# A decoder block on eight cores: the modulation weights are loaded ahead of x, and the root of the first norm is taken on token columns

## The chip, the cores and the metric

The kernel runs on all 8 cores of one Trainium2 chip. Each core makes 64 of the 512 tokens of the output; the cores don't speak to each other, and each reads its own copy of the weights. The time is that of the slowest core, in microseconds (us). The kernel before takes 445.76 us, the median of 3 runs (445.1 to 445.94).

## The reference

One decoder block over x (512 tokens by 1024 channels), modulated by six vectors that are made of a conditioning vector c; all of it is float32. What matters here is the first norm and what follows at once:

```
mod = silu(c) @ w_ada + b_ada;  shift1, scale1, gate1, ... = split(mod, 6)
h   = x * rsqrt(mean(x*x) + eps) * g_norm1 * (1 + scale1) + shift1
z   = h @ w_in;  xr, gr, q, k, v, fl, mg = split(z)
xr  = causal depthwise convolution of xr, 4 taps   # 1280 channels, 10 tiles of 128
hr  = linear recurrence of xr, gates from xr       # then attention from q, k, v and fl
```

The root `rsqrt(...)` is one number for each token. `g_norm1 * (1 + scale1)` and `shift1` are one number for each channel. After this stage come the attention, two projections merged by gates, an output projection, a gated feed-forward net with a second norm, and a last norm.

## The kernel before

x lies with channels on the partitions: `x_t` is 8 k-tiles of 128 channels by 512 tokens (2 MiB in all). A matmul over 1024 channels is therefore 8 matmuls that add up in one bank of PSUM; the kernel calls such a result a panel. There are 8 banks, used in turn in the order of a list (`panel_order`), and each panel is copied out by ScalarE ("A") or VectorE ("D"). TensorE runs the list from top to bottom, so the list is its order; the other engines' orders are written out by hand, and semaphores tie them together.

Weights come in chunks of 1 MiB into a ring of 9 slots (`w_ring`), in the order of a second list (`STREAM`), all issued by SyncE on one queue. A chunk whose slot was used waits until the last panel that read the slot is done. The stream begins with four chunks of `ada1` (the columns of `w_ada` for scale1, numbers 4 to 7), then `xr` chunk 0 (the weights of xr tiles 0 and 1), four chunks of `ada1` for shift1 (0 to 3), and `xr` chunk 1 (tiles 2 and 3). x itself is loaded before the stream, in four transfers. A second stream of modulation weights (`ada_w`) is issued by GpSimd from the moment that the last of those eight `ada1` chunks is there.

The first stage, on the lines of the profile:

- ScalarE squares x (L581). TensorE sums the squares of each token over the channels with a matrix of ones (panel `ss1`, L1233), which gives the sum on every partition. VectorE makes the mean (L873), ScalarE the root (L585), VectorE its reciprocal and one Newton step on 128x512 (L824 to L827): the tile `rs1`.
- `ada_rows` n (L1249) multiplies c with two chunks of `ada1`; a copy (`acc`, L589 and L870) and `ada` n (L1263) turn the result into columns, and VectorE adds the bias (L860, tile `mod`). Panels 2 and 3 are scale1, panels 0 and 1 are shift1. From panels 2 and 3 comes `gs1` (L878), the gain of each channel.
- VectorE writes `x_t = x_t * gs1 * rs1` (L882), 8 k-tiles. With that TensorE makes xr tiles 0 and 1 (L1301) before shift1 is known; what shift1 adds to them is one number for each channel (panel `shift_xr`, L1318), which ScalarE adds later (L603).
- When shift1 is there, ScalarE and VectorE write `h_t = x_t + shift1` (L594, L890), four k-tiles each, and TensorE makes xr tile 2 and all that follows from `h_t`.

From xr tile 2 on, TensorE goes through ten rounds: a tile of xr, two gate matmuls (L1309), a transposed piece of h. VectorE does the convolution (L907), the recurrence and part of the later modulation sums (L853, L856), ScalarE the sigmoids and exponentials. The last panel of the kernel, `down` (L1530), reads 12 chunks of weights.

Of the kernel before, what the change touches and what calls it, by code (L numbers as in the profile page):

```python
# [27 lines left out]
ACT = mybir.ActivationFunctionType  # L28
# [77 lines left out]
def panel_order():  # L106
# [102 lines left out]
def build_program():  # L209
# [18 lines left out]
    with ctx:  # L228
# [25 lines left out]
        ms1, rs1, newton1 = (at(n, kb, [P, T]) for n, kb in (("ms1", 54.25), ("rs1", 56.25), ("newton1", 58.25)))  # L254
# [69 lines left out]
        small = at("small", 131.5, [P, 304])  # L324
# [33 lines left out]
        x_loaded = [sem(f"x_loaded{n}") for n in range(4)]  # L358
# [14 lines left out]
        xr_shifted = sem("xr_shifted")  # L373
# [202 lines left out]
        def _(ae):  # L576
            ae.wait_ge(vec_loaded, 16)
            ae.activation(csig, vec[:, V_C:V_C + KD], ACT.Sigmoid).then_inc(csig_done, 1)
            for n in range(4):
                ae.wait_ge(x_loaded[n], 16)  # L580
                ae.activation(h_t[:, 2 * n:2 * n + 2], x_t[:, 2 * n:2 * n + 2], ACT.Square).then_inc(sq1_done, 1)  # L581
            ae.wait_ge(lam_step, 1)
            ae.activation(lam_e, lam_a, ACT.Exp).then_inc(lam_exp, 1)
            wait_drained(ae, "ss1", 0)
            ae.activation(rs1[:, :], ms1[:, :], ACT.Sqrt).then_inc(root1, 1)  # L585

            for n in (2, 3):
                b = wait_panel(ae, "ada_rows", n)
                ae.activation(acc[ACC_OF[n]][:, :], ps[:, b, :], ACT.Copy).then_inc(act_drained, 1)  # L589


            wait_drained(ae, "ada", 1)
            for k in range(0, KD, 2):
                ae.activation(h_t[:, k], x_t[:, k], ACT.Identity, bias=mod[:, M_SH1 + k:M_SH1 + k + 1]).then_inc(h_act, 1)  # L594

            def copy_xr(t):
# [4 lines left out]
                if t < XR_EARLY:  # L601
                    wait_drained(ae, "shift_xr", 0)
                    ae.activation(xr[t % 2][:, :], source, ACT.Identity, bias=shift_xr[:, t:t + 1]).then_inc(xr_shifted, 1)  # L603
                    ae.wait_ge(xr_shifted, t + 1)
                    source = xr[t % 2][:, :]
                else:
                    ae.activation(xr[t % 2][:, :], source, ACT.Copy)
# [51 lines left out]
            copy_xr(0)  # L659
            copy_xr(1)  # L660
# [150 lines left out]
        def _(ve):  # L811
# [68 lines left out]
            ve.wait_ge(gs1_done, 1)  # L880
            for k in range(KD):
# [311 lines left out]
        def _(te):  # L1193
# [97 lines left out]
            def run_xr(t):  # L1291
# [280 lines left out]
            run = {"ss1": run_ss1, "ada": run_ada, "ada_rows": run_ada_rows, "xr": run_xr,  # L1572
# [84 lines left out]
```

## Time and profile before

| | us |
|---|---|
| median of 3 runs | 445.76 |
| the profiled execution | 449.25 |
| its span on the slowest core (core 3) | 447.7 |
| the spans of the other cores | 439.0 to 446.7 |
| TensorE busy on core 3 | 418.2 (93%) |
| VectorE busy | 252.8 (56%) |
| ScalarE busy | 171.4 (38%) |
| bytes that the DMA engines moved | 121.19 MB, mean 271 GB/s |

TensorE counts as busy in nine tenths or more of nearly every slice of the span but the first three and the last two. Matmuls are pipelined, so "busy" doesn't mean "at its peak". A float32 matmul is executed in two passes, so a count in the timeline is twice that in the program.

### The profile page before, as it was taken

The numbers are of one execution on the slowest core, as the hardware profiler recorded it, in microseconds if no ns is written. First come the engines' busy times: TensorE is split into PE (matmuls) and PEld (weight loads), VectorE is DVE, ScalarE is ACT, GpSimd is POOL, SyncE is SP. The second block draws the span as 40 slices with busy tenths as digits, with TensorE's granted clock in tenths as the row PEclk, the third lists the DMA queues.
The fourth block names the chain that finished last, engine by engine and source line by source line (L and its number), as shares of the span: only waits on it lengthen the run. The fifth ranks groups of instructions, "written<-read, shape, count | busy, mean of one in ns | idle before, by whom it ended". The sixth has DMA issues, their size and how long they took to land.

```text
span 447.7 us, 6799 instructions; the slowest of 8 cores (439.0 to 447.7 us)
## 1 busy us (share of the span) xinstructions
PE 418.2 (93%) x2302; PEld 283.5 (63%) x2302; DVE 252.8 (56%) x456; ACT 171.4 (38%) x245; POOL 22.6 (5%) x73
## 2 busy tenths in 40 slices
PE   3759999999999999999999999998999999999962
PEld 1223554555458899977679988988988544545320
DVE  0343246799998974787866335465011477676503
ACT  3500144969676672446431012110100558272200
POOL 2321000000000000000010000000000000000000
PEclk9968999999999999999999999999999599999997
DMA  8999999743545989999999665588899489999990
GB/s 197 313 337 329 325 327 330 274 151 137 200 165 196 281 284 285 318 322 341 337 342 320 258 220 173 190 261 269 277 332 311 148 274 310 341 335 340 342 307 29
DMA packets 17549, 121.19 MB, mean 271 GB/s; under 512 B 1955, under 2 KB 2467, under 8 KB 3181
## 3 DMA queue, kind: packets, MB, share of 16 engines
q1 hardware_dynamic: 14061, 95.60, 65.2%
q0 software_dynamic: 3456, 25.17, 16.7%
q8 instruction: 19, 0.31, 0.3%
q14 instruction: 13, 0.11, 0.1%
HBM read 120.50 MB, written 0.26 MB: 270 GB/s over the span
## 4 chain that ended last, share of the span: by engine, by line
PE 86%; DMA 10%; DVE 1%; SPq 1%; issue 1%; ACT 1%; DVEq 0%; ACTq 0%
PE ps L1218 21%; PE ps L1301 16%; PE ps L1426 6%; PE ps L1397 6%; DMA w_late<-w_down 6%; PE ps L1530 5%; DMA w_ring<-w_ada 4%; PE ps L1488 4%; PE ps L1490 4%; PE ps L1489 4%; PE ps L1309 4%; PE ps L1385 3%; PE ps L1263 2%; PE ps L1249 1%; PE ps L1278 1%; PE ps L1275 1%
## 5 line engine op out<-in xcount | busy, mean ns | idle before, releaser
L856 DVE SCALAR_TENSOR_TENSOR acc<-ada_w,c_pad,acc 128x512 f32<-128x512 f32 x84 | 63.0, 750 | 8.4 <-DVE acc L856 0.5
L1301 PE MATMUL ps<-h_t,w_ring 128*128 128x512 f32 x128 | 56.4, 593 | 0.0
L1301 PEld LDWEIGHTS ps<-h_t,w_ring 128*128 128x128 f32 x128 | 23.7, 190 | 26.8 <-issue 26.8
L1218 PEld LDWEIGHTS ps<-h_t,w_ring 128*128 128x128 f32 x288 | 32.6, 192 | 0.5 <-issue 0.5
L1218 PE MATMUL ps<-h_t,w_ring 128*128 128x96 f32 x288 | 32.8, 275 | 0.0
L1397 PE MATMUL ps<-qw,h_t 128*128 128x264 f32 x128 | 29.7, 387 | 0.0
L1426 PE MATMUL ps<-p_t,h_nat 128*128 128x264 f32 x128 | 28.9, 387 | 0.0
L1426 PEld LDWEIGHTS ps<-p_t,h_nat 128*128 128x128 f32 x128 | 24.2, 190 | 4.8 <-issue 0.8
L1490 PE MATMUL ps<-w_lo,h_split 128*66 128x512 f32 x68 | 26.7, 393 | 0.0
L1397 PEld LDWEIGHTS ps<-qw,h_t 128*128 128x128 f32 x128 | 24.0, 190 | 4.1
L442 DVE TENSOR_TENSOR w_lo<-w_ring,gf_hi 128x2048 fp32r<-128x2048 f32 x9 | 20.3, 2289 | 10.5 <-ACT gf_hi L434 10.5
L522 POOL DMA_DIRECT2D ada_w<-w_ada x24 | 13.0, 541 | 262.6 <-DVE acc L856 234.6
L907 DVE SCALAR_TENSOR_TENSOR xc<-xr,vec_sb,xc 128x511 f32<-128x511 f32 (+2 forms) x30 | 22.5, 750 | 3.1
L442 DVE TENSOR_TENSOR w_lo<-w_ring,mg_hi 128x2048 fp32r<-128x2048 f32 x8 | 18.3, 2290 | 5.3 <-ACT mg_hi L434 5.3
L1530 PE MATMUL ps<-w_ring,act 128*64 128x512 f32 x72 | 16.7, 598 | 3.8 <-DMA w_ring<-w_down 3.8
L1488 PE MATMUL ps<-gf_hi,h_split 128*66 128x512 f32 x48 | 19.2, 401 | 0.0
L1309 PE MATMUL ps<-xc,lru_w 128*128 128x512 f32 x40 | 19.0, 596 | 0.0
L1489 PE MATMUL ps<-gf_hi,h_split 128*66 128x512 f32 x48 | 18.9, 393 | 0.0
L434 ACT ACTIVATE gf_hi<-w_ring 128x2048 fp32r<-128x2048 f32 x9 | 16.8, 1904 | 4.6 <-DMA w_ring<-w_gf 4.6
L434 ACT ACTIVATE mg_hi<-w_ring 128x2048 fp32r<-128x2048 f32 x8 | 15.3, 1906 | 8.6 <-PE ps L1490 8.6
L1218 PE MATMUL ps<-yrnn,w_ring 128*128 128x96 f32 x160 | 18.2, 275 | 0.0
L1218 PEld LDWEIGHTS ps<-yrnn,w_ring 128*128 128x128 f32 x160 | 18.1, 192 | 0.1
(230 smaller groups left out, 667.8 us busy)
## 6 DMA issues: line engine op xcount, KB each, us to landing
ada_w<-w_ada POOLq DMA_DIRECT2D x24, 1024.0 KB, 7.8
w_ring<-w_uf SPq DMA_DIRECT2D x9, 1024.0 KB, 9.2
w_ring<-w_gf SPq DMA_DIRECT2D x9, 1024.0 KB, 12.0
w_ring<-w_down SPq DMA_DIRECT2D x9, 1024.0 KB, 23.2
w_ring<-w_ada SPq DMA_DIRECT2D x8, 1024.0 KB, 22.7
w_ring<-w_mg SPq DMA_DIRECT2D x8, 1024.0 KB, 16.1
w_ring<-w_xr SPq DMA_DIRECT2D x5, 1024.0 KB, 34.3
w_ring<-w_gr SPq DMA_DIRECT2D x5, 1024.0 KB, 5.6
```

The source lines that it names most:

```text
L434: eng.activation(hi, raw, ACT.Copy).then_inc(hi_done[name], 1)
L442: eng.tensor_tensor(lo, raw, hi.bitcast(F32), ALU.subtract).then_inc(lo_done[name], 1)
L856: ve.scalar_tensor_tensor(a, w[:, j], c_pad[:, k, 0:1], a, ALU.mult, ALU.add).then_inc(ada_part, 1)
L1218: ins = te.matmul(ps[:, bank, col:col + W], weight(name, tile0 + k), rhs(k), start=k == 0, stop=k == k_tiles - 1)
L1301: ins = te.matmul(ps[:, bank, :], weight("xr", KD * t + k), rhs(k), start=k == 0, stop=k == KD - 1)
L1309: te.matmul(ps[:, bank, :], lru_w[:, 2 * t + which], xc[t % 3][:, :], start=True, stop=True)\
L1397: ins = te.matmul(ps[:, bank, 0:HQ], h_t[:, k, P * kb:P * kb + P], qw[:, k, HQ * half:HQ * half + HQ], start=k == 0, stop=k == KD - 1)
L1426: ins = te.matmul(ps[:, bank, 0:HQ], h_nat[:, kb, P * k:P * k + P], p_t[:, kb, HQ * half:HQ * half + HQ], start=kb == 0, stop=kb == NB - 1)
L1488: te.matmul(ps[0:Q, bank, :], tokens[:, LO, k], hi[:, cols], start=k == 0, stop=False)
L1489: te.matmul(ps[0:Q, bank, :], tokens[:, HI, k], hi[:, cols], start=False, stop=False)
L1490: ins = te.matmul(ps[0:Q, bank, :], tokens[:, HI, k], lo[:, cols], start=False, stop=k == KD - 1)
L1530: ins = te.matmul(ps[HALF * s:HALF * s + OWN, bank, :], tokens(k), w[:, T * (2 * kk + s):T * (2 * kk + s) + T], start=k == 0, stop=k == k_ ...
```

## The change

The order of SyncE's loads: x is no longer in front of the stream but behind its first five chunks (`ada1` 4 to 7 and `xr` 0), and in eight transfers of one k-tile, not in four of two.

The root: TensorE no longer sums squares as its first work. ScalarE squares each k-tile as it lands; VectorE adds the eight squares into one tile; TensorE then takes the sums with four matmuls that put tokens on partitions (4 columns of 128 tokens), in the middle of xr tile 1. Mean, root, reciprocal and Newton step work on 128x4. To bring the result back, VectorE writes it onto the diagonals of four blocks (`rs_diag`) and one matmul with ones (`rs_rows`) spreads it as `rs1`, which ScalarE copies.

xr tiles 0 and 1 are made of `x_t * gs1` alone; VectorE multiplies their result by `rs1` later, on xr (a number for each token goes through the matmul). So `h_t` is written in two steps, `x_t * rs1` and then `+ shift1`.

In TensorE's list, xr tile 1 moves ahead of `ada_rows` 0 and 1, whose copies move from VectorE to ScalarE.

```diff
-    o = [("ss1", 0, "D")]
-    o += [("ada_rows", 2, "A"), ("ada", 2, "D"), ("ada_rows", 3, "A"), ("ada", 3, "D"), ("xr", 0, "A"),
-          ("ada_rows", 0, "D"), ("ada_rows", 1, "D"), ("xr", 1, "A"), ("ada", 0, "D"), ("ada", 1, "D"),
-          ("shift_xr", 0, "D")]
+    o = [("ada_rows", 2, "A"), ("ada", 2, "D"), ("ada_rows", 3, "A"), ("ada", 3, "D"),
+         ("xr", 0, "A"), ("ss1", 0, "D"), ("xr", 1, "A"), ("rs_rows", 0, "A"), ("ada_rows", 0, "A"), ("ada_rows", 1, "A"),
+         ("ada", 0, "D"), ("ada", 1, "D"), ("shift_xr", 0, "D")]
...
-            for n in range(4):
-                sp.dma_start(x_t[:, 2 * n:2 * n + 2], x_in[:, 2 * n:2 * n + 2]).then_inc(x_loaded[n], 16)
             for n, (name, c) in enumerate(STREAM):
+                if n == N_ADA1 + 1:
+                    for k in range(KD):
+                        sp.dma_start(x_t[:, k], x_in[:, k]).then_inc(x_loaded[k], 16)
...
-            b = wait_panel(ve, "ss1", 0)
-            ve.tensor_scalar(ms1[:, :], ps[:, b, :], 1.0 / D, EPS, ALU.mult, ALU.add).then_inc(dve_drained, 1)
-            rsqrt(ms1[:, :], rs1[:, :], newton1[:, :], root1)
...
+            def scale_x(k):
+                ve.wait_ge(sq1_done, k + 1)
+                ve.tensor_scalar(x_t[:, k], x_t[:, k], gs1[:, k:k + 1], None, ALU.mult).then_inc(xg_done, 1)
+            def add_squares(k):
+                ve.wait_ge(sq1_done, k + 1)
+                if k > 1:
+                    ve.wait_ge(ss_step, k - 1)
+                ve.tensor_tensor(h_t[:, 0], h_t[:, 0], h_t[:, k], ALU.add).then_inc(ss_step, 1)
...
+            rsqrt(ms_cols, rs_cols, newton_cols, root1)
+            ve.tensor_tensor(rs_diag[:, :, :], ident[:, :].unsqueeze(1).broadcast_to([P, NB, P]),
+                             rs_cols.unsqueeze(2).broadcast_to([P, NB, P]), ALU.mult).then_inc(diag_done, 1)
+            wait_drained(ve, "rs_rows", 0)
             for k in range(KD):
-                ve.scalar_tensor_tensor(x_t[:, k], x_t[:, k], gs1[:, k:k + 1], rs1[:, :], ALU.mult, ALU.mult)\
-                    .then_inc(xg_done, 1)
-            ada_rows(0)
-            ada_rows(1)
+                ve.tensor_tensor(h_t[:, k], x_t[:, k], rs1[:, :], ALU.mult).then_inc(hx_done, 1)
             ada_bias(0)
             ada_bias(1)
...
+            for t in range(XR_EARLY):
+                wait_drained(ve, "xr", t)
+                ve.tensor_tensor(xr[t % 2][:, :], xr[t % 2][:, :], rs1[:, :], ALU.mult).then_inc(xr_scaled, 1)
...
+            def run_ss1():
+                bank = free_bank("ss1", 0)
+                te.wait_ge(consts, 5)
+                te.wait_ge(ss_step, KD - 1)
+                for kb in range(NB):
+                    ins = te.matmul(ps[:, bank, W * kb:W * kb + W], h_t[:, 0, P * kb:P * kb + P], ones[:, 0:W],
+                                    start=True, stop=True)
+                ins.then_inc(panel_done, 1)
+            def run_rs_rows(_):
+                bank = free_bank("rs_rows", 0)
+                te.wait_ge(diag_done, 1)
+                te.matmul(ps[:, bank, :], ones[:, :], rs_diag[:, :, :], start=True, stop=True).then_inc(panel_done, 1)
...
                     ins = te.matmul(ps[:, bank, :], weight("xr", KD * t + k), rhs(k), start=k == 0, stop=k == KD - 1)
+                    if (t, k) == (1, 3):
+                        run_ss1()
```

TensorE before, from its first matmul to xr tile 2. L1233 is `ss1`, L1249 `ada_rows`, L1263 `ada`, L1301 a tile of xr, L1318 `shift_xr`; a row is a run of like matmuls.

```order
L1233 MATMUL ps<-h_t,ones 128x512 x8
L1249 MATMUL ps<-w_ring_139,c_pad 32x512 x4
L1249 MATMUL ps<-w_ring_140,c_pad 32x512 x4
...
L1263 MATMUL ps<-ones,acc_122 128x96 x4
L1301 MATMUL ps<-x_t_sb,w_ring_143 128x512 x8
L1249 MATMUL ps<-w_ring_144,c_pad 32x512 x4
...
L1249 MATMUL ps<-w_ring_147,c_pad 32x512 x4
L1301 MATMUL ps<-x_t_sb,w_ring_143 128x512 x8
L1263 MATMUL ps<-ones,acc_123 128x96 x4
L1263 MATMUL ps<-ones,acc_122 128x96 x4
L1318 MATMUL ps<-mod,w_ring_143 128x96 x16
L1301 MATMUL ps<-h_t,w_ring_139 128x512 x8
```

The same place now; L1299 is `ada_rows`, L1313 `ada`, L1351 a tile of xr, L1282 the new `ss1`, L1290 `rs_rows`, L1370 `shift_xr`.

```order
L1299 MATMUL ps<-w_ring_138,c_pad 32x512 x4
...
L1313 MATMUL ps<-ones,acc_121 128x96 x4
L1351 MATMUL ps<-x_t_sb,w_ring_142 128x512 x12
L1282 MATMUL ps<-ones,h_t 128x96 x4
L1351 MATMUL ps<-x_t_sb,w_ring_142 128x512 x4
L1290 MATMUL ps<-rs_diag,ones 128x512
L1299 MATMUL ps<-w_ring_143,c_pad 32x512 x4
...
L1299 MATMUL ps<-w_ring_146,c_pad 32x512 x4
L1313 MATMUL ps<-ones,acc_122 128x96 x4
L1313 MATMUL ps<-ones,acc_121 128x96 x4
L1370 MATMUL ps<-mod,w_ring_142 128x96 x16
L1351 MATMUL ps<-h_t,w_ring_138 128x512 x8
```

The eight matmuls on squares are gone from the front; xr tiles 0 and 1 stand together, with the four small matmuls of `ss1` in the second of them; `ada_rows` 0 and 1 stand behind both.

VectorE before, from the mean of squares to the addition of shift1; L860 is the bias of an `ada` panel, L882 the scaling of x.

```order
L873 TENSOR_SCALAR ms_63<-ps 128x512
L824 RECIPROCAL rs_64<-rs_64 128x512
...
L860 TENSOR_TENSOR mod<-ps,vec_sb 128x4 x2
L878 SCALAR_TENSOR_TENSOR small<-mod,vec_sb 128x8
L882 SCALAR_TENSOR_TENSOR x_t_sb<-x_t_sb,small,rs_64 128x512 x8
L870 COPY acc_123<-ps 128x512
L870 COPY acc_122<-ps 128x512
L860 TENSOR_TENSOR mod<-ps,vec_sb 128x4 x2
L890 TENSOR_SCALAR h_t<-x_t_sb,mod 128x512 x4
```

The same place now; L893 scales x by gs1, L900 adds squares, L917 writes x times the root, L879 is the bias.

```order
L879 TENSOR_TENSOR mod<-ps,vec_sb 128x4 x2
L887 SCALAR_TENSOR_TENSOR small<-mod,vec_sb 128x8
L893 TENSOR_SCALAR x_t_sb<-x_t_sb,small 128x512 x2
L900 TENSOR_TENSOR h_t<-h_t 128x512
...
L893 TENSOR_SCALAR x_t_sb<-x_t_sb,small 128x512 x2
L900 TENSOR_TENSOR h_t<-h_t 128x512 x4
L910 TENSOR_SCALAR small<-ps 128x4
...
L913 TENSOR_TENSOR rs_diag<-ident,small 128x512
L917 TENSOR_TENSOR h_t<-x_t_sb,rs_64 128x512 x8
L879 TENSOR_TENSOR mod<-ps,vec_sb 128x4 x2
L923 TENSOR_SCALAR h_t<-h_t,mod 128x512 x4
```

The second pair of L879 rows, the bias of shift1, stands behind the eight multiplications of L917, which stood ahead of xr tile 0 before (as L882).

## Rows read from the trace of the kernel before

**Rows 1.** Chain of waits, core 3: start us, us, what.

```profile
6.28 20.03 DMA w_ring<-w_ada
...
413.04 24.64 DMA w_late<-w_down
```

**Rows 2.** Timeline, TensorE, core 3: start, us, engine, line, op, count [idle before].

```profile
7.48 9.66 PE L1233 MATMUL ps<-h_t,ones 128*128 128x512 f32 x16 [7.48 <-ACT h_t L581]
...
29.23 2.00 PE L1263 MATMUL ps<-ones,acc 128*128 128x96 f32 x8 [0.86 <-ACT acc L589]
32.79 8.87 PE L1301 MATMUL ps<-x_t_sb,w_ring 128*128 128x512 f32 x16 [1.56 <-DVE x_t_sb L882]
41.59 3.64 PE L1249 MATMUL ps<-w_ring,c_pad 128*32 128x512 f32 x32
45.16 7.13 PE L1301 MATMUL ps<-x_t_sb,w_ring 128*128 128x512 f32 x16
52.13 1.92 PE L1263 MATMUL ps<-ones,acc 128*128 128x96 f32 x16
54.47 3.78 PE L1318 MATMUL ps<-mod,w_ring 128*128 128x96 f32 x32 [0.42 <-DVE mod L860]
```

**Rows 3.** Who waited for whom, TensorE from 58 us: us, times, longest.

```profile
PE ps L1530 <- DMA w_ring<-w_down: 3.8, 3, 1.9
```

**Rows 4.** Stretches, core 3: busy of each engine, PEclk, DMA share, GB/s.

```profile
25.00:30.00 5.00, 2.70 (x12) 1.03 (x12) 0.85 (x2) 0.60 (x1) 0.73 (x2) 0.61 1.00 329
30.00:35.00 5.00, 3.44 (x9) 2.16 (x9) 3.44 (x7) 0.00 (x0) 0.00 (x0) 0.50 1.01 360
...
90.00:100.00 10.00, 10.00 (x33) 4.94 (x32) 9.36 (x20) 6.03 (x10) 0.53 (x1) 1.00 0.43 137
```

**Rows 5.** Stretches of the x loads and of the next chunks, core 3.

```profile
3.40:13.20 9.80, 5.72 (x8) 2.29 (x9) 0.34 (x2) 4.66 (x5) 0.26 (x2) 1.00 0.97 257
13.20:29.80 16.60, 10.67 (x53) 3.76 (x52) 6.67 (x8) 5.66 (x7) 5.97 (x22) 0.89 1.00 322
```

**Rows 6.** DMA issues, core 3: count, KB each, us to landing.

```profile
vec_sb<-vec SPq DMA_DIRECT2D x1, 146.0 KB, 2.3
...
w_ring<-w_xr SPq DMA_DIRECT2D x1, 1024.0 KB, 22.7
...
w_ring<-w_xr SPq DMA_DIRECT2D x1, 1024.0 KB, 24.2
```

**Rows 7.** Timeline, SyncE's issues, core 3.

```profile
7.10 0.58 SPq L477 DMA_DIRECT2D w_ring<-w_xr  x1
...
21.22 0.33 SPq L477 DMA_DIRECT2D w_ring<-w_xr  x1
```

**Rows 8.** Timeline, GpSimd, core 3.

```profile
42.88 1.32 POOL L522 DMA_DIRECT2D ada_w<-w_ada  x2 [16.99 <-DMA w_ring<-w_ada]
```

**Rows 9.** Timeline, VectorE to 70 us, core 3.

```profile
25.09 0.69 DVE L827 SCALAR_TENSOR_TENSOR rs<-newton,rs 128x512 f32<-128x512 f32 x1
...
31.89 5.39 DVE L882 SCALAR_TENSOR_TENSOR x_t_sb<-x_t_sb,small,rs 128x512 f32<-128x512 f32 x8
...
54.43 1.67 DVE L890 TENSOR_SCALAR h_t<-x_t_sb,mod 128x512 f32<-128x512 f32 x4
```

**Rows 10.** Timeline, ScalarE, core 3.

```profile
13.26 1.06 ACT L581 ACTIVATE h_t<-x_t_sb 128x1024 f32<-128x1024 f32 x1 [0.72 <-DMA x_t_sb<-x_t]
```

**Rows 11.** Timeline, TensorE, core 4.

```profile
27.97 1.10 PE L1263 MATMUL ps<-ones,acc 128*128 128x96 f32 x8 [0.86 <-ACT acc L589]
30.64 8.66 PE L1301 MATMUL ps<-x_t_sb,w_ring 128*128 128x512 f32 x16 [1.56 <-DVE x_t_sb L882]
```

**Rows 12.** Timeline, TensorE, core 1.

```profile
32.46 10.16 PE L1301 MATMUL ps<-x_t_sb,w_ring 128*128 128x512 f32 x16 [1.56 <-DVE x_t_sb L882]
```

**Rows 13.** Timeline, VectorE from 58 us, core 3.

```profile
73.60 0.69 DVE L925 TENSOR_TENSOR ig<-ig,xc 128x512 f32<-128x512 f32 x1
74.21 0.48 DVE L853 TENSOR_SCALAR acc<-ada_w,c_pad 128x512 f32<-128x512 f32 x1
```

More of the change, by code:

```diff
@@ L252, in build_program @@
         ev = [at(f"ev{n}", 62.25 + 2 * n, [P, T]) for n in range(2)]
-        ms1, rs1, newton1 = (at(n, kb, [P, T]) for n, kb in (("ms1", 54.25), ("rs1", 56.25), ("newton1", 58.25)))
+        rs_diag, rs1 = at("rs_diag", 54.25, [P, NB, P]), at("rs1", 56.25, [P, T])
         qw = at("qw", 32.25, [P, KD, H * Q])
@@ L323, in build_program @@
         mod = at("mod", 131, [P, KD + W])
-        small = at("small", 131.5, [P, 304])
+        small = at("small", 131.5, [P, 316])
         row_const = at("row_const", 205.75, [8, T])
@@ L338, in cols @@
             taken += n
-            assert taken <= 304
+            assert taken <= 316
             return small[0:rows, taken - n:taken]
         shift_xr = cols(XR_EARLY)
+        ms_cols, rs_cols, newton_cols = (cols(NB) for _ in range(3))
         csig, gs1, gs2 = (cols(KD) for _ in range(3))
@@ L357, in build_program @@
         ada_loaded = [sem(f"ada_loaded{n}") for n in range(ADA_RING)]
-        x_loaded = [sem(f"x_loaded{n}") for n in range(4)]
+        x_loaded = [sem(f"x_loaded{n}") for n in range(KD)]
         vec_loaded, fgate_loaded, lru_loaded = sem("vec_loaded"), sem("fgate_loaded"), sem("lru_loaded")
@@ L578, in _ @@
             ae.activation(csig, vec[:, V_C:V_C + KD], ACT.Sigmoid).then_inc(csig_done, 1)
-            for n in range(4):
-                ae.wait_ge(x_loaded[n], 16)
-                ae.activation(h_t[:, 2 * n:2 * n + 2], x_t[:, 2 * n:2 * n + 2], ACT.Square).then_inc(sq1_done, 1)
             ae.wait_ge(lam_step, 1)
             ae.activation(lam_e, lam_a, ACT.Exp).then_inc(lam_exp, 1)
-            wait_drained(ae, "ss1", 0)
-            ae.activation(rs1[:, :], ms1[:, :], ACT.Sqrt).then_inc(root1, 1)
+            ae.wait_ge(consts, 3)
+            ae.activation(rs3, ones[:, 0:1], ACT.Sqrt)
             for n in (2, 3):
@@ L589, in _, with copy_out, start_xc, shift_early @@
                 ae.activation(acc[ACC_OF[n]][:, :], ps[:, b, :], ACT.Copy).then_inc(act_drained, 1)
+            for k in range(KD):
+                ae.wait_ge(x_loaded[k], 16)
+                ae.activation(h_t[:, k], x_t[:, k], ACT.Square).then_inc(sq1_done, 1)
+            def copy_out(name, i, tile):
+                b = wait_panel(ae, name, i)
+                ae.activation(tile[:, :], ps[:, b, :], ACT.Copy).then_inc(act_drained, 1)
+            copy_out("xr", 0, xr[0])
+            wait_drained(ae, "ss1", 0)
+            ae.activation(rs_cols, ms_cols, ACT.Sqrt).then_inc(root1, 1)
+            copy_out("xr", 1, xr[1])
+            copy_out("rs_rows", 0, rs1)
+            copy_out("ada_rows", 0, acc[ACC_OF[0]])
+            ae.wait_ge(panel_done, PANEL_NO["ada", 3] + 1)
+            copy_out("ada_rows", 1, acc[ACC_OF[1]])
             wait_drained(ae, "ada", 1)
             for k in range(0, KD, 2):
-                ae.activation(h_t[:, k], x_t[:, k], ACT.Identity, bias=mod[:, M_SH1 + k:M_SH1 + k + 1]).then_inc(h_act, 1)
+                ae.wait_ge(hx_done, k + 1)
+                ae.activation(h_t[:, k], h_t[:, k], ACT.Identity, bias=mod[:, M_SH1 + k:M_SH1 + k + 1]).then_inc(h_act, 1)
+            def start_xc(t, source, done):
+                col = V_CW + (CW - 1) * NR + t
+                ae.activation(xc[t % 3][:, :], source, ACT.Identity, scale=vec[:, col:col + 1],
+                              bias=vec[:, V_CB + t:V_CB + t + 1]).then_inc(done, 1)
+            def shift_early(t):
+                ae.wait_ge(xr_scaled, t + 1)
+                wait_drained(ae, "shift_xr", 0)
+                own_xr = xr[t % 2][:, :]
+                ae.activation(own_xr, own_xr, ACT.Identity, bias=shift_xr[:, t:t + 1]).then_inc(xr_shifted, 1)
+                ae.wait_ge(xr_shifted, t + 1)
+                start_xc(t, own_xr, xc_started)
             def copy_xr(t):
@@ L600, in copy_xr @@
                 source = ps[:, b, :]
[L601 to L607, printed above, removed]
+                ae.activation(xr[t % 2][:, :], source, ACT.Copy)
                 if t >= 3:
@@ L611, in copy_xr @@
                     ae.wait_ge(panel_done, PANEL_NO["gate_i", t - 3] + 1)
-                col = V_CW + (CW - 1) * NR + t
-                ae.activation(xc[t % 3][:, :], source, ACT.Identity, scale=vec[:, col:col + 1],
-                              bias=vec[:, V_CB + t:V_CB + t + 1]).then_inc(act_drained, 1)
+                start_xc(t, source, act_drained)
             def sigmoids(t):
@@ L657, in copy_q @@
                     .then_inc(act_drained, 1)
-            copy_xr(0)
-            copy_xr(1)
+            shift_early(0)
+            shift_early(1)
             for t in range(NR):
@@ L1570, in run_ss3 @@
                 te.matmul(ps[:, bank, 0:1], pair[:, :], sum3, start=True, stop=True).then_inc(panel_done, 1)
-            run = {"ss1": run_ss1, "ada": run_ada, "ada_rows": run_ada_rows, "xr": run_xr,
+            run = {"ss1": lambda _: None, "rs_rows": run_rs_rows, "ada": run_ada, "ada_rows": run_ada_rows, "xr": run_xr,
                    "gate_r": lambda t: run_gate(0, t), "gate_i": lambda t: run_gate(1, t), "fl_rows": run_fl_rows, "fl": run_fl, "shift_xr": run_shift_xr,
```

32 lines of the change are left out of this document (20 added, 12 removed).

## The prediction, made before the changed kernel ran

> **What bounds the kernel now.** I read the chain of waits first. Core 3, the slowest, hangs on two DMA stretches and on TensorE in between: 20.03 us from 6.28 us on until the eighth MiB-sized piece, the last `ada1` chunk for scale1, has landed at 26.3 us, and 24.64 us for weights of `down` at the end [rows 1]. Then the timeline of TensorE: from 32.79 us it goes without a real pause through xr tile 0, `ada_rows`, xr tile 1, `ada` and `shift_xr`, which ends, and xr tile 2 begins, at 54.47 + 3.78 = 58.25 us [rows 2]. Then its waits after 58 us: the largest in total is 3.8 us, for w_down [rows 3]. So whatever brings xr tile 2 forward should bring the end forward, if loads and VectorE follow. The question is a single number: when does `shift_xr` start, now 54.47 us?
>
> Before, the start is a DMA sum. x (2 MiB) and four chunks lie ahead of scale1. x has landed at 13.2 us, for ScalarE squares its last quarter at 13.26 after a wait for it [rows 10]; `xr` chunk 0 lands at 7.10 + 22.7 = 29.8 us, `xr` chunk 1 at 21.22 + 24.2 = 45.4 us; the last `ada1` chunk at 42.7 us or so, for GpSimd waits for it and issues at 42.88 [rows 6 to 8].
>
> **The change part by part.**
>
> *The loads.* The bytes up to the last `ada1` chunk are the same, so 42.7 us stays; only scale1 comes earlier, by what 2 MiB cost. At the 322 GB/s of the chunks that is 2.097 / 0.322 = 6.5 us; the x loads themselves took 13.2 - 3.4 = 9.8 us (vec before them had landed at 3.4), a stretch at 257 GB/s [rows 5, 10]. Is the slow opening a property of x or of whatever comes first? I take the second, since the opening is slow while the queue is filled from nothing, and count 6.5 us; 9.8 stays as the other end. Scale1 is then complete at 26.3 - 6.5 = 19.8 us, and the first scaling of x, 31.89 - 26.3 = 5.59 us behind it (second half of `ada_rows`, copy, `ada`, bias, `gs1`) [rows 1, 9], at 25.4 us.
>
> *x itself.* `xr` chunk 0 lands at 29.8 - 6.5 = 23.3 us, and x behind it. Transfers of 256 KB with 2-KB rows don't occur in the trace. The near rows: 6.5 us at the rate of the chunks, 9.8 us at that of x in 512-KB transfers [rows 5]; far off, eight transfers that don't overlap, each at least the 2.3 us of vec, 18.4 us [rows 6]. I take 8 us, between the two near ones: k-tile 0 at 24.3, k-tile 7 at 31.3 us. A square costs 1.06 / 2 = 0.53 us [rows 10], so k-tile 0 is squared at about 25.0: just hidden behind `gs1`. SyncE needs 0.58 us for the issue of a chunk [rows 7]; eight issues of x behind that one, at no more than this, are done by about 12 us, long before they matter.
>
> The Trainium skill (DMA: Bandwidth & Descriptors, section Bandwidth) speaks against this part: transfers should be at least 1 MiB to reach 75% of the peak rate. By that x in eighths of 2 MiB would come slower than the 6.5 us, towards the far bound. The trace agrees only a little: 257 against 322 GB/s for half-size transfers in the opening.
>
> *xr tile 0.* It starts one scaling later, 1.67 / 4 = 0.42 us [rows 9], plus 0.14 us to TensorE: 26.0 us (32.79 before). TensorE's clock: granted 0.61 and 0.50 of full between 25 and 35 us [rows 4], i.e. at the lower level, after the long run on squares (9.66 us from 7.48) and then bursts of 1 to 2 us; during xr tile 0 it came back [rows 2]. The changed order has no squares, only bursts, so I count the lower level at 26.0 too. With the clock full the tile takes 7.13 us [rows 2]; on the cores it took 8.66 to 10.16 us, 8.87 on core 3 [rows 2, 11, 12]. I take 9.4, the middle: end at 35.4 us. k-tile 7 (31.3 + 0.53 + 0.42, with handovers 32.5) comes in time. VectorE does 8 scalings of 0.42 and 3 additions before k-tile 7, and 4 additions behind it by 0.69 and a handover of 0.1: squares summed at about 35.8 us.
>
> The Trainium skill (TensorE: Matmul & The Clock Gate, section on HAM oscillation) has the rule that matmul bursts divided by waits for DMA each begin at the lower clock. The trace agrees: core 3's `ada` between two waits took 2.00 us, the same one on core 4 1.10 [rows 2, 11]. By the rule the 9.4 us stand; without it the tile would take 7.13 and the kernel 2.3 us less.
>
> *xr tile 1 and the root.* Half of the tile, 3.55 us, ends at 39.0; the sums are there since 35.8, so nothing waits. Four small matmuls cost half of the two `ada` panels, 1.92 / 2, about 0.9 us [rows 2]; the second half ends at 43.4. Beside it, from 39.9: mean, root, reciprocal, Newton step on 128x4 (seven handovers with instructions of 0.2 us, some 1.7 us) and the diagonal, 0.7 us: ready at 42.4, hidden with 1 us to spare. `rs_rows` is one matmul like those of a tile, 7.13 / 8 = 0.9 us: 44.3 us. The old root on 128x512 was hidden behind scale1, so dropping it returns nothing by itself: it was ready at 25.8 us, `gs1` only at 31.8 [rows 9].
>
> *Two branches behind it.* TensorE: `ada_rows` 0 and 1, 3.6 us to 47.9 (their last chunk is there since 42.7), copy with handover 0.86, `ada` 1 0.9: 49.7 us. ScalarE and VectorE: `rs1` copied with handover, 0.86 [rows 2], 45.15; then eight multiplications of 128x512. Two tensors in float32 follow each other by 74.21 - 73.60 = 0.61 us [rows 13]; 8 x 0.61 + 0.1 = 5.0 us, to 50.1. VectorE's own branch ends last, since the bias of shift1 now stands behind it. This is the price of the change: before, the 5.39 us of scaling lay beside xr tile 0 [rows 9]. Then bias and handover, 0.42 + 0.16: `shift_xr` starts at 50.65 us.
>
> *The sum.* 54.47 - 50.65 = 3.8 us earlier on core 3. There xr tile 0 was short before (8.87 against my 9.4); for cores like core 1 (10.16) the same sum gives 4.6 or more. The slowest core is drawn among such cores, so I take 4.1 us. Of the rest, `xr` chunk 1 (45.4 us) is in time for tile 2 at 54.4; xr tiles 0 and 1 are multiplied by `rs1` (0.7 us each) while `shift_xr` runs (3.78 us), and ScalarE's additions keep their distance to its end. The loads follow, because the DMA queues run empty well before they matter: their busy share falls to 0.43 between 90 and 100 us [rows 4]. The profiled execution takes 449.25 us, with a span of 447.7; it becomes 445.15. It lies 3.5 us above the median, and I take the same 4.1 us from that: 445.76 - 4.1 = **441.7 us**.
>
> **The rivals.**
>
> *A. The slow opening belongs to x.* Then scale1 comes 9.8 us earlier, at 16.5, and the first scaling could begin at 22.1; but x needs 9.8 us from 20.0, so k-tile 7 is ready at 31.1 and tile 0 ends at about 32.2 us, 3.2 earlier than counted. Time: 441.7 - 3.2 = 438.5. For it: 257 against 322 GB/s. Against it: whatever is loaded first also pays for the first descriptors and for eight cores that start at once.
>
> *B. The gain doesn't reach the end.* w_down is on the chain for 24.64 us, TensorE waits 3.8 us for it [rows 1, 3]; if that stream ran at its own pace, TensorE would come earlier and wait longer. Time 445.5. Against it: its loads are issued into slots that TensorE has to free, and the queues are empty in between.
>
> *C. x trickles in: slower than before.* Place: the eight small x transfers behind 5 MiB of weights. If each paid its way alone (18.4 us), k-tile 7 would land at 41.7 and tile 0 end at 41.7 + 0.53 + 0.42 + 0.14 + 0.9 + 0.3, about 44.0, 8.6 us later than counted: 441.7 + 8.6 = 450.3. It decides from the point where tile 0 ends 4.1 us late, at 39.5: k-tile 7 landing at 37.2, x taking 13.9 us. Against it: the stretch of the four x transfers of before moved 257 GB/s, which four that wait for each other would not [rows 5]. The rule of the Trainium skill on small transfers, named above (DMA: Bandwidth & Descriptors, section Bandwidth), leads towards this rival.
>
> *D. The lower clock lasts.* If TensorE stays at the lower level through all of xr tile 0, that takes twice 7.13, 14.2 us in place of 9.4, and all behind it comes 4.8 us later: 446.5 us, no gain. Against it: the clock came back within xr tile 0 on the cores shown, and none took more than 10.16 us [rows 2, 11, 12].
>
> **How the numbers follow.** Forecast 0.63, A 0.17, B 0.08, C 0.06, D 0.06. 0.2% (0.9 us) is about what a measurement can tell from no change. Forecast and A are faster; B is the same; D is split between faster in part, where the clock returns on the way (0.04), same (0.01) and slower (0.01); C is slower. So faster 0.84, same 0.09, slower 0.07. The forecast's own range is 440.0 to 443.5 (multiplications at 0.75 instead of 0.61 us cost 1.1; tile 0 between 8.66 and 10.16 us moves it by 0.75 each way). With A, and part of D and B, it is 438.2 to 444.6.
>
> **What would show it.** The first scaling of x near 25.4 us and xr tile 0 near 26.0; its length 8.7 to 10.2 us, with the granted clock at the lower level at its start; no wait inside xr tile 1; `rs_rows` at once behind it; VectorE's eight multiplications over about 5 us and `shift_xr` waiting for VectorE, near 50.6 us; xr tile 2 near 54.4 us, and from there on the old timeline, moved by about 4 us. The prediction is wrong if k-tiles of x come more than 1.3 us apart, if xr tile 0 waits inside, if a second pause appears before `shift_xr`, or if TensorE's waits for w_down grow by what was won.

## The result and the profile after

The changed kernel takes 441.13 us (median of 4 runs, 440.22 to 442.0) against 445.63 for the kernel before in the same session: a ratio of 0.990, 95% interval 0.9876 to 0.9923. The profiled execution took 441.47 us; its slowest core, core 4, has a span of 439.9, the other cores 436.2 to 438.9. Some executions of several kernels here show a lower granted clock on one die or both and take several per cent longer; the medians and ratios of this document leave them out.

The page of the changed kernel: span, TensorE's busy time, the granted clock in 40 slices, and the shares of the chain that ended last.

```profile
span 439.9 us, 6851 instructions; the slowest of 8 cores (436.2 to 439.9 us)
PE 412.3 (94%) x2296; PEld 280.9 (64%) x2296; DVE 255.5 (58%) x472; ACT 174.7 (40%) x255; POOL 21.6 (5%) x73
PEclk9999999999999999999999999999999699999998
PE 86%; DMA 9%; DVE 2%; issue 1%; ACT 1%; SPq 0%; DVEq 0%; ACTq 0%
```

The chain of waits of core 4 up to xr tile 2 (start, us, what) answers to [rows 1, 2].

```profile
2.91 16.73 DMA w_ring<-w_ada
...
25.91 12.50 PE ps L1351 x24
38.41 0.86 PE ps L1282 x8
39.28 3.46 PE ps L1351 x8
42.74 0.87 PE ps L1290 x2
...
44.40 3.90 DVE h_t L917 x7
...
48.62 0.59 DVE h_t L917
...
49.59 3.78 PE ps L1370 x32
```

The DMA stretch ends at 19.64 us (2.91 + 16.73), on core 3 before at 26.31. Then the chain runs through xr tile 0 and half of tile 1 (the 24), the sums of squares (L1282), the other half, the root's rows (L1290), VectorE's multiplications by the root (L917) and `shift_xr` (L1370) at 49.59 us.

The same on core 4 in the timelines of TensorE, ScalarE and VectorE (start, us, engine, line, what, count, and in brackets the idle time before it and what ended it).

```profile
22.57 1.99 PE L1313 MATMUL ps<-ones,acc 128*128 128x96 f32 x8 [0.86 <-ACT acc L586]
47.10 2.04 PE L1313 MATMUL ps<-ones,acc 128*128 128x96 f32 x16
```

```profile
23.58 2.56 ACT L589 ACTIVATE h_t<-x_t_sb 128x512 f32<-128x512 f32 x4 [1.16 <-DMA x_t_sb<-x_t]
...
30.28 1.25 ACT L589 ACTIVATE h_t<-x_t_sb 128x512 f32<-128x512 f32 x2 [1.55 <-DMA x_t_sb<-x_t]
```

```profile
25.28 0.88 DVE L893 TENSOR_SCALAR x_t_sb<-x_t_sb,small 128x512 f32<-128x512 f32 x2 [0.17 <-DVE small L887]
...
31.02 1.11 DVE L893 TENSOR_SCALAR x_t_sb<-x_t_sb,small 128x512 f32<-128x512 f32 x2 [1.10 <-ACT h_t L589]
...
41.04 0.69 DVE L913 TENSOR_TENSOR rs_diag<-ident,small 128x512 f32<-128x512 f32 x1
44.40 4.91 DVE L917 TENSOR_TENSOR h_t<-x_t_sb,rs 128x512 f32<-128x512 f32 x8 [2.67 <-ACT rs L593]
49.22 0.23 DVE L879 TENSOR_TENSOR mod<-ps,vec_sb 128x4 f32<-128x4 f32 x2
```

The squares wait for x at 23.58 and again 1.55 us for its last k-tiles at 30.28, and the scaling waits for the squares; TensorE has no pause within the 24 matmuls on this core. Behind the root the two branches end within 0.1 us of each other: TensorE's `ada` at 47.10 + 2.04 = 49.14, VectorE's last multiplication at 49.2. The bias (L879) follows at 49.22 with no idle time ahead of it.

Two landmarks over all eight cores carry the comparison: the start of xr tile 0 and that of `shift_xr`. Before, their means are 31.58 and 53.82 us; now they are 24.79 and 48.50. From there the program is rigid for a long way: the panel that makes `qw` starts 121.67 us behind `shift_xr` on every core, in both kernels, and the output projection, the first panel that reads `merged`, 275.6 us behind it. The rest is not rigid: from that projection to the end of the span the cores take 111.1 to 117.6 us before and 112.2 to 114.9 now. TensorE's waits for w_down lie in that rest, and they have not grown: 3.6 us before and 2.9 now in the mean of the cores. On core 4, from 53 us on, where [rows 3] shows 3.8:

```profile
PE ps L1582 <- DMA w_ring<-w_down: 2.5, 3, 1.2
```

So the two traces differ by 5.3 us at `shift_xr` and by 6.8 in the mean of the spans (444.56 and 437.78), yet the times differ by 4.5. The trace of before is a late one: nine other executions of it, beside the first experiments, have a mean span of 441.3 us. Against those the changed kernel's 437.7 (mean of four) is 3.6 us less in the mean of the cores, 4.9 in the median of the slowest.

### The profile page after: what moved, and what is told of

Same layout as the page of the kernel before. It is cut to its first block, busy times and chain, and to the rows that moved or that the text cites. A ratio compares the mean times of both kernels' runs of the same rounds, so it can differ in the third digit from the quotient of the medians.

```text
span 439.9 us, 6851 instructions; the slowest of 8 cores (436.2 to 439.9 us)
## 1 busy us (share of the span) xinstructions
PE 412.3 (94%) x2296; PEld 280.9 (64%) x2296; DVE 255.5 (58%) x472; ACT 174.7 (40%) x255; POOL 21.6 (5%) x73
## 3 DMA queue, kind: packets, MB, share of 16 engines
q0 software_dynamic: 3456, 25.17, 16.5%
## 4 chain that ended last, share of the span: by engine, by line
PE 86%; DMA 9%; DVE 2%; issue 1%; ACT 1%; SPq 0%; DVEq 0%; ACTq 0%
PE ps L1257 21%; PE ps L1351 16%; PE ps L1478 7%; PE ps L1449 7%; PE ps L1582 5%; DMA w_late<-w_down 5%; PE ps L1540 4%; PE ps L1542 4%; PE ps L1541 4%; PE ps L1361 4%; DMA w_ring<-w_ada 4%; PE ps L1437 3%; PE ps L1313 2%; DVE h_t L917 1%; PE ps L1328 1%; PE ps L1370 1%
## 5 line engine op out<-in xcount | busy, mean ns | idle before, releaser
L1351 PE MATMUL ps<-h_t,w_ring 128*128 128x512 f32 x128 | 56.4, 593 | 0.0
L1351 PEld LDWEIGHTS ps<-h_t,w_ring 128*128 128x128 f32 x128 | 23.7, 190 | 26.8 <-issue 26.8
L1299 PE MATMUL ps<-w_ring,c_pad 128*32 128x512 f32 x64 | 11.4, 827 | 11.2 <-DMA w_ring<-w_ada 11.2
```

## The experiments

The theory: the gain comes from scale1 landing earlier, and it can be had only because the root no longer stands ahead of xr tile 0. Rivals: the new form of the root saves time by itself; the load order does; the lower clock or small transfers of x eat a large part. Ratios below are to the kernel before, from runs beside it on the same chip; the changed kernel's is 0.990 (0.9876 to 0.9923). "Landmarks" are the two means over the cores: start of xr tile 0, start of `shift_xr`.

**x first again** (the change without its load order).

```diff
+            for k in range(KD):
+                sp.dma_start(x_t[:, k], x_in[:, k]).then_inc(x_loaded[k], 16)
             for n, (name, c) in enumerate(STREAM):
-                if n == N_ADA1 + 1:
-                    for k in range(KD):
-                        sp.dma_start(x_t[:, k], x_in[:, k]).then_inc(x_loaded[k], 16)
```

> The changed kernel (441.1 us) with one thing undone: x is loaded in front of the weights again, still in eight transfers. Theory (the gain is scale1 coming 6 to 7 us earlier, and the new order of the work by itself costs a little, because the multiplications by the root now stand behind xr tile 1): xr tile 0 starts near 31.5 us as before the change, shift_xr 23.8 us later, as the changed kernel's trace shows from the start of tile 0 to that of shift_xr, so near 55 us against about 54 before the change; time 447 us, slower than the kernel before (445.6). Rival (the root on token columns and the late use of it give the gain, the order of the loads doesn't matter): 441 to 442 us.

Measured: 447.59 us, ratio 1.0038 (1.0019 to 1.0058), landmarks 30.45 and 53.15. TensorE on core 2:

```profile
28.77 1.10 PE L1312 MATMUL ps<-ones,acc 128*128 128x96 f32 x8 [0.87 <-ACT acc L585]
31.23 12.24 PE L1350 MATMUL ps<-x_t_sb,w_ring 128*128 128x512 f32 x24 [1.35 <-DVE x_t_sb L892]
...
54.63 3.78 PE L1369 MATMUL ps<-mod,w_ring 128*128 128x96 f32 x32 [0.45 <-DVE mod L878]
```

With x in front, scale1's row sums are taken at 28.77 and the tile waits for scale1, as before. The new form of the root alone is a loss of 0.4%. Which part of it costs this, no run separates. On this core TensorE's last `ada` ends at 54.19 us and VectorE's eight multiplications at 54.26, so both branches have grown alike: TensorE's by the sums and the root's rows (0.86 and 0.96 us), VectorE's by the multiplications that now stand behind the root. Against the changed kernel's trace the landmark of `shift_xr` is 4.65 us later and the mean span 4.5 us longer (442.25 and 437.78): what the load order wins at the start reaches the end.

**The load order alone** (the kernel before, x behind five chunks; `ss1`, squares and root then stand behind scale1, since x is not there sooner).

```diff
-    o = [("ss1", 0, "D")]
-    o += [("ada_rows", 2, "A"), ("ada", 2, "D"), ("ada_rows", 3, "A"), ("ada", 3, "D"), ("xr", 0, "A"),
+    o = [("ada_rows", 2, "A"), ("ada", 2, "D"), ("ada_rows", 3, "A"), ("ada", 3, "D"), ("ss1", 0, "D"), ("xr", 0, "A"),
...
```

> The kernel before (445.6 us) with only the loads changed: the four x transfers go behind the first five chunks, and the panel of the sum of squares, the squares and the root go behind scale1, otherwise as before (root on 128x512, ahead of xr tile 0). Theory (the early scale1 is worth nothing unless the root is out of xr tile 0's way): x is complete at about 30 us, the sum of squares at 33, mean, root, reciprocal and Newton step take another 8.5 us as in the trace of before (17.1 to 25.8), xr tile 0 starts near 42 in place of 32.8: 454 to 456 us. Rival (the order of the loads alone makes the gain): 441 to 443 us.

Measured: 458.13 us, ratio 1.0267 (1.0247 to 1.0287), landmarks 42.80 and 64.72. TensorE on core 6:

```profile
25.04 10.03 PE L1234 MATMUL ps<-h_t,ones 128*128 128x512 f32 x16 [2.58 <-ACT h_t L588]
43.45 9.36 PE L1302 MATMUL ps<-x_t_sb,w_ring 128*128 128x512 f32 x16 [8.38 <-DVE x_t_sb L883]
```

TensorE stands idle for 8.38 us while VectorE takes the root on 128x512 and scales the first k-tile. Either half of the change alone makes the kernel slower; both together gain 1%.

**xr tile 1 and the root behind `ada_rows` 0 and 1.**

```diff
-         ("xr", 0, "A"), ("ss1", 0, "D"), ("xr", 1, "A"), ("rs_rows", 0, "A"), ("ada_rows", 0, "A"), ("ada_rows", 1, "A"),
+         ("xr", 0, "A"), ("ada_rows", 0, "A"), ("ada_rows", 1, "A"), ("ss1", 0, "D"), ("xr", 1, "A"), ("rs_rows", 0, "A"),
...
```

ScalarE's copies follow the same order.

> The changed kernel with one thing undone: xr tile 1, with the sums of squares in it, and the spread of the root stand behind the two ada_rows panels of shift1 again. Theory (xr tile 1 ahead of them fills TensorE's wait for the last ada1 chunk, and the root must not come late): TensorE waits inside ada_rows until about 43 us, tile 1, sums and spread take 9 us from 43.6 on, the copy and the eight multiplications 6 more, shift_xr starts near 58.5, some 9 us later than in the changed kernel: 450 us. Rival (the place of tile 1 doesn't matter, since TensorE does the same work in either order): 441 us.

Measured: 454.71 and 455.46 us, ratio 1.0205 (1.0181 to 1.0230; two runs only), landmarks 24.82 and 60.26. TensorE on core 2:

```profile
40.26 1.06 PE L1299 MATMUL ps<-w_ring,c_pad 128*32 128x512 f32 x8 [2.27 <-DMA w_ring<-w_ada]
43.43 1.93 PE L1299 MATMUL ps<-w_ring,c_pad 128*32 128x512 f32 x8 [2.10 <-DMA w_ring<-w_ada]
45.29 5.34 PE L1351 MATMUL ps<-x_t_sb,w_ring 128*128 128x512 f32 x8
...
61.80 5.41 PE L1370 MATMUL ps<-mod,w_ring 128*128 128x96 f32 x32 [4.23 <-DVE mod L879]
```

The tile starts as early as in the changed kernel, but TensorE then waits for the chunks of shift1 (2.27 and 2.10 us on this core), drops to the lower clock level (1.93 us for what took 1.06), and the root comes late. I had expected 450; it was some 5 us more. The eight multiplications, alone at the end, had been counted; what had not is the clock: the first half of tile 1 took 5.34 us (3.63 for the eight matmuls of its second half), and `shift_xr`, behind 4.23 us of waiting, 5.41 us (3.78 in the changed kernel). From 45 to 50 us the granted clock was 0.64, from 60 to 65 us 0.73. Moving xr tile 1 ahead of those chunks is a third part that the gain needs.

**x in four transfers of 512 KB.**

```diff
-                    for k in range(KD):
-                        sp.dma_start(x_t[:, k], x_in[:, k]).then_inc(x_loaded[k], 16)
+                    for k in range(0, KD, 2):
+                        sp.dma_start(x_t[:, k:k + 2], x_in[:, k:k + 2]).then_inc(x_loaded[k], 16)
...
```

> The changed kernel with x in four transfers of 512 KB in the same place, not eight of 256 KB. Theory (transfers in the queue overlap, so their size hardly matters, and TensorE is behind x by the end of tile 0): 440.5 to 441.8 us, no difference that can be told. Rival (small transfers come slower, as the Trainium skill's page DMA: Bandwidth & Descriptors has it in its section Bandwidth; four land x sooner): 439 to 440 us.

Measured: 441.84 us, ratio 0.9911 (0.9894 to 0.9928), landmarks 25.44 and 49.72. No difference in time that can be told; the tile starts 0.6 us later, as its first k-tile comes with its neighbour (the first square starts at 24.07 us in the mean of the cores, 22.97 in the changed kernel). The Trainium skill (DMA: Bandwidth & Descriptors, section Bandwidth) asks for transfers of at least 1 MiB to reach 75% of the peak rate. Both sizes here lie below that, so the runs don't test it; between 256 and 512 KB, in a queue that is full around them, they show no loss.

**Four variants whose times can't be used.** In one session the kernel before itself took 454.8 us, and 22 of 23 runs of the variants 474.4 to 513.2 us; the other one, of e7, took 447.44 us, 0.984 of the kernel before beside it, and a single run proves nothing. Filler matmuls that keep TensorE busy before xr tile 0 (e5), the first xr chunk in two halves with x between them (e6), both (e7), both and the root earlier (e8):

> The changed kernel with filler matmuls (ones times ones, into a bank that nothing reads yet) in TensorE's pauses before xr tile 0, so that the clock is at its higher level when tile 0 starts. In the changed kernel's trace tile 0 and half of tile 1 took 12.0 to 13.6 us, 10.6 would be the full rate; core 2, which had the full clock all along, still took 12.0, since it waited 1.12 us for x inside. Theory (the lower clock costs some us on cores 1, 4 and 7, but behind it stands the arrival of x, whose last k-tile is squared at about 31 us): 440.0 to 441.0 us, at most 1 us better. Rival (the clock is what bounds tile 0): 438 us, 3 us better.

> The changed kernel with chunk 0 of xr loaded in two halves: the weights of tile 0, then x, then the weights of tile 1; so x comes 0.5 MiB, about 1.6 us, earlier. Theory (scale1, not x, releases tile 0 on most cores, and with the lower clock TensorE is behind x anyhow): under 1 us better, 440.3 to 441.2 us. Rival (x's arrival sets the end of tile 0): 439.5 us.

> Both: filler matmuls and x 0.5 MiB earlier, the order of the root as in the changed kernel. Theory (each hides the other, together they free tile 0): tile 0 starts near 23.5 us and with half of tile 1 takes 10.6 to 11.5 us, so the half ends near 35 in place of 36.8 to 38.4 us; the sums of squares (four additions behind the last k-tile) are ready only at about 33.5, no wait; shift_xr near 46.5 to 47 on all cores: 439 us. Rival (the two don't add, as the last ada1 chunk at 42 to 43.7 us bounds next): 440.5 us.

> As the run before, and the root earlier: five of the seven additions of squares ahead of the last scaling, the sums after two matmuls of tile 1 (not four), the spread of the root after six (not behind the tile), so that VectorE's eight multiplications start some 2 us earlier and TensorE's branch (ada_rows, ada) ends last. Theory (behind tile 1 two branches end at the same time in the changed kernel; with tile 0 freed, the branch through VectorE is the later one by 1 to 2 us until the root is earlier): 0.5 to 1.5 us better than the run before, 438 us, shift_xr near 45.8. Rival (the loads of shift1 bound it, the root's place makes no difference): same as the run before, 439 us.

Their landmarks in the traces: 24.84 and 48.22, 24.54 and 48.61, 24.48 and 48.21, 24.00 and 47.28 us. None moves `shift_xr` by more than 1.2 us, in traces of such long executions. The split alone (e6) and the split with fillers (e7) were not timed again, so what they are worth stays open; e5, e8 and the root alone were.

**The root earlier.** The sums of squares after two matmuls of xr tile 1 and the root's rows after six; ScalarE copies the rows ahead of tile 1, and five of VectorE's seven additions stand ahead of its last scaling.

```diff
-                    if (t, k) == (1, 3):
+                    if (t, k) == (1, 1):
                         run_ss1()
+                    if (t, k) == (1, 5):
+                        run_rs_rows()
...
```

> The changed kernel with the root's rows made in the middle of xr tile 1's half instead of behind it, and the eviction of that half behind the root: VectorE can write x's normed copy some 1.8 us earlier. If VectorE's normed copy ends last before shift_xr by what the prediction counted (0.4 us), shift_xr starts 0.4 us earlier than in the changed kernel and the ratio to the kernel before falls from 0.990 to 0.989. If the two branches tie, as the trace of the changed kernel shows on core 4 (TensorE's modulation rows end at 49.14, the normed copy at 49.2), TensorE takes over and nothing moves: shift_xr at 48.4 on the mean of the cores, ratio 0.990, within 0.2 per cent of the changed kernel.

Measured: 441.94 us, ratio 0.9883 (0.9864 to 0.9903), landmarks 25.37 and 49.24: 23.87 us between them, 23.71 in the changed kernel. VectorE on core 4:

```profile
42.80 4.91 DVE L917 TENSOR_TENSOR h_t<-x_t_sb,rs 128x512 f32<-128x512 f32 x8 [2.66 <-ACT rs L593]
48.46 0.16 DVE L879 TENSOR_TENSOR mod<-ps,vec_sb 128x4 f32<-128x4 f32 x1 [0.75 <-PE ps L1313]
49.37 0.16 DVE L879 TENSOR_TENSOR mod<-ps,vec_sb 128x4 f32<-128x4 f32 x1 [0.75 <-PE ps L1313]
```

The multiplications start earlier, end at 47.7, and VectorE now waits for TensorE. The branches tied; nothing was to be had.

**Filler matmuls alone** (e5's kernel again; they stand ahead of and between the row sums of scale1 and ahead of xr tile 0).

```diff
+            def idle_fill(n, cols):
+                for _ in range(n):
+                    te.matmul(ps[:, 7, 0:cols], ones[:, :], h_fill[:, 0:cols], start=True, stop=True)
...
```

> The changed kernel with filler matmuls on TensorE between the row sums of scale1, so that its granted clock is raised before xr tile 0 starts; nothing else moves. If the lower clock level at the start is what xr tile 0 costs beyond its full-speed 5.4 + 3.6 us, tile 0 and the half of tile 1 take 12.9 instead of 16.2 us and shift_xr starts 3 us earlier: ratio 0.983. If x's arrival paces tile 0 (its last k-tile cannot be scaled before about 31 us whatever the clock), tile 0 still ends near 31.5 + the last squares and shift_xr moves by less than 0.5 us: ratio 0.989 to 0.990.

Measured: 441.99 us, ratio 0.9875 (0.9844 to 0.9905), landmarks 24.96 and 47.81. TensorE on core 5:

```profile
21.25 1.10 PE L1328 MATMUL ps<-ones,acc 128*128 128x96 f32 x8 [0.23 <-ACT acc L589]
...
25.10 10.78 PE L1368 MATMUL ps<-x_t_sb,w_ring 128*128 128x512 f32 x24 [1.85 <-DVE x_t_sb L896]
...
47.05 3.11 PE L1387 MATMUL ps<-mod,w_ring 128*128 128x96 f32 x26 [0.45 <-DVE mod L882]
```

On this core the clock stays at its upper level: 24 matmuls take 10.78 us, at the rate of the 3.63 us of the eight behind them. The start is no earlier, for it waits for x. The second `ada` takes 1.10 us on all eight cores, yet in the stretch from 25 to 30 us the granted clock reads 0.66 to 0.69 on four of them (core 4:)

```profile
25.00:30.00 5.00, 4.65 (x7) 1.88 (x8) 4.23 (x11) 4.13 (x7) 0.00 (x0) 0.69 1.05 331
```

Those four reach `shift_xr` at 48.53 us in the mean, the other four at 47.09, and 48.50 is the mean of the changed kernel. So the lower level costs about 1.4 us at `shift_xr` here. At the end less of it is left: the spans of the two groups are 438.1 and 437.7 us in the mean, the slowest core (5, 438.9) is one that kept the upper level, and the mean of all eight, 437.9, is that of the changed kernel (437.8), though `shift_xr` comes 0.7 us sooner here. The difference arises behind the output projection, in the part that is not rigid; what makes that part longer these rows don't show. Neither expected case came: the first had a mistake in it (24 + 8 matmuls at full speed are 14.5 us, not 9), and the second let x pace the whole tile, while x paces its start. Why four cores fell back although TensorE had been kept busy as on the others, these rows don't tell.

**All three** (e8's kernel again: fillers, split, root earlier).

> The changed kernel with three edits at once: the filler matmuls, the root in the middle of xr tile 1's half, and the first xr chunk loaded in two halves with x between them (x starts 512 KB earlier, about 1.7 us at 300 GB/s). If x's arrival paces the opening, x's last k-tile comes 1.7 us earlier and, with VectorE out of the way, shift_xr starts 1.2 to 1.7 us earlier than in the changed kernel (46.8 to 47.3 on the mean of the cores): ratio 0.986 to 0.987, about 439.6 us. If weights pace it instead (the second half of the chunk and the last modulation chunks land behind x in the same queue), the wait moves to the last modulation chunk of the second vector and the ratio stays at 0.990.

Measured: two runs of 441.71 and 443.35 us, without an interval, against a median of 447.4 for before; landmarks 24.94 and 49.53. TensorE on core 4:

```profile
25.82 9.40 PE L1374 MATMUL ps<-x_t_sb,w_ring 128*128 128x512 f32 x20 [2.25 <-DVE x_t_sb L900]
...
46.16 1.06 PE L1318 MATMUL ps<-w_ring,c_pad 128*32 128x512 f32 x8 [1.32 <-DMA w_ring<-w_ada]
```

A new wait of 1.3 to 1.9 us for the last chunk of shift1 stands in TensorE's rows on seven cores. What VectorE and TensorE gained is given back to the load stream, and the stream itself is later: GpSimd, which waits for that chunk, issues at 46.4 us in the mean of the cores, and at 42.5 in the changed kernel. The other kernels with the split show the same (e6 45.1, e7 44.8, e8 44.0), e5 without it does not (42.6). The DMA engines are as busy as before (on core 4 a share of 0.93 to 1.08 in every 5-us stretch from 15 to 45 us), but over these 30 us they move 302 GB/s in the mean, and 323 in the changed kernel. So the split delays shift1; by what mechanism stays open. No variant that could be timed beats the changed kernel by more than the intervals allow.

## Why the prediction came out as it did

It forecast 441.7 us from the load order, and 441.13 was measured. Its main mechanism, an earlier scale1 whose gain passes to the end, was shown by the first two experiments and by the rigid stretch behind `shift_xr`. By its steps:

- *Scale1 complete at 19.8 us, first scaling at 25.4.* Core 4: 19.64 and 25.28, but on most cores scale1 was there sooner: on core 6 TensorE takes its last chunk at 18.36 us after a wait for it, on cores 0 and 3 it comes to it without a wait, by about 18.5. The slow opening belongs to whatever comes first: the first stretch of weights moved 77 GB/s, the next 295 (below). Rival A, with scale1 at 16.5, falls.
- *x within 8 us.* Its last k-tiles came at about 30.3 us on core 4 (the wait of the squares at 30.28), forecast 31.3, and at about 28.5 to 30.2 on the others. Rival C falls, and transfers of 512 KB were no better.
- *xr tile 0 at 26.0 us.* Core 4: 25.91, but the mean is 24.79. The step that failed is the clock: I counted the lower level at the start on all cores. On five cores the second `ada` took 1.10 us, not 2.0, so scale1 was made sooner, and the start then waited for x (rows of core 2 below). The loads are a second part: core 3 had the lower level (1.99 us) and still started at 24.69, since its scale1 and its first k-tile (squared at 22.23 us, counted to land at 24.3) came earlier than forecast.
- *9.4 + 3.55 us for tile 0 and half of tile 1.* 12.0 to 13.6 us for these 24 matmuls, pauses for x included. Without the lower level I counted 2.3 us less; the four cores that kept the upper level with the fillers came 1.4 us earlier. Rival D, the level lasting through the whole tile, falls.
- *Root hidden, rows at once behind tile 1.* Yes: the diagonal is ready at 41.73, tile 1 ends at 42.74.
- *VectorE's branch ends last, 0.4 us behind TensorE's.* Off in size: 0.1 us, and the earlier root showed a tie. The multiplications took 4.82 us (5.0 forecast). The earlier start of tile 0 (1.2 us), the shorter tiles and this put `shift_xr` at 48.50 in the mean, not 50.65.
- *The sum.* The steps were set against core 3 of a late execution of before. Its tile 0 and `shift_xr` lie later than usual (mean span 444.6, other executions 441.3), and my new times were later than the real ones by about 2 us; the two errors partly cancelled in the difference of 4.1 us, which was then taken from the median. Measured: 4.5 in the medians. That the forecast lies only 0.6 us from the measured time is in part luck.
- *Rival B, the gain stays off the end.* The waits for w_down went from 3.8 (core 3) to 2.5 us (core 4). It falls for this change; the 0.7 us that the fillers won at `shift_xr` did not show in the spans.
- *The signs of being wrong.* Two of the four that were named came true on some cores. K-tiles of x came more than 1.3 us apart: on core 4 two squares that each waited for x start at 28.09 and 30.28. And xr tile 0 waited inside: 1.12 us on core 2, 0.56 on core 0. The waits inside did not make these two cores late: their `shift_xr` started at 48.10 and 47.92 us, ahead of the mean.

TensorE of the changed kernel on core 2: the upper level since the second `ada`, and waits for scaled x all the same.

```profile
14.88 2.00 PE L1313 MATMUL ps<-ones,acc 128*128 128x96 f32 x8 [0.86 <-ACT acc L586]
...
21.20 1.10 PE L1313 MATMUL ps<-ones,acc 128*128 128x96 f32 x8 [0.86 <-ACT acc L586]
24.93 5.49 PE L1351 MATMUL ps<-x_t_sb,w_ring 128*128 128x512 f32 x12 [2.62 <-DVE x_t_sb L893]
31.54 5.39 PE L1351 MATMUL ps<-x_t_sb,w_ring 128*128 128x512 f32 x12 [1.12 <-DVE x_t_sb L893]
```

The clock step rested on reading cores 3 and 4 of the kernel before as two cases [rows 2, 11]. They were one: on core 4, too, TensorE had waited for the last chunk, and its `ada` behind it took 1.10 us all the same.

```profile
26.05 1.07 PE L1249 MATMUL ps<-w_ring,c_pad 128*32 128x512 f32 x8 [1.86 <-DMA w_ring<-w_ada]
```

In the case of the Trainium skill (TensorE: Matmul & The Clock Gate, section HAM oscillation) bursts that are shorter than the waits for DMA between them each start at the lower clock. In the changed kernel's core 2 the two waits for DMA between the bursts were 1.33 and 0.31 us, shorter than the bursts of 1.28 to 2.00 us, and there the first `ada` ran at the lower level (2.00 us) and the second at the upper (1.10 us).

## What to carry to other kernels

When one load order delays a dependent chain, look for what else stands on the early tensor: the order pays only once that work is moved off the path, and each half alone may be a loss, as both were here. Where two branches meet, forecast both ends, for a gain on one is capped by the other. Take a difference from a profiled execution only after asking how late that execution is. And look where the rigid part of a program ends: behind it, a small gain can be lost again.

## What was not expected of the hardware

The opening of the stream is slow whatever leads it: with x in front, the first two stretches of core 4 moved 135 and 229 GB/s, with weights in front 77 and 295, nearly the same sum. Stretches of core 4 of the changed kernel (busy time of PE, PEld, DVE, ACT and POOL, then PEclk, DMA share, GB/s):

```profile
0.00:5.00 5.00, 0.00 (x0) 0.00 (x0) 0.17 (x1) 1.22 (x1) 2.67 (x19) 1.00 0.51 77
5.00:10.00 5.00, 1.09 (x8) 0.23 (x8) 0.56 (x3) 3.25 (x6) 1.52 (x7) 1.00 0.97 295
10.00:15.00 5.00, 2.78 (x13) 0.26 (x9) 0.00 (x0) 0.60 (x1) 2.91 (x13) 1.00 1.02 323
...
20.00:25.00 5.00, 3.70 (x16) 1.78 (x8) 0.23 (x2) 1.93 (x4) 0.00 (x0) 1.00 0.94 331
```

The column PEclk reads 1.00 in the stretch from 20 to 25 us, while `ada` at 22.57 on this core took 1.99 us, what took 1.10 on core 2. On this core and in these first stretches the durations of like matmuls tell the level, and the column does not.
